# Matmuls without a reader at the start and at four seams of an eight-phase float32 network on one core

**Profiler page.** The page is one execution under the profiler, slowest core; times in us unless marked ns, Lnnn a source line. Parts: engine busy times, 40 slices in busy tenths (PEclk is TensorE's granted clock), DMA queues, the critical chain, the costliest instruction groups (busy, mean ns, idle before and its releaser), DMA issues.

```text
span 1415.4 us, 28198 instructions
## 1 busy us (share of the span) xinstructions
PE 1361.8 (96%) x10866; PEld 1184.5 (84%) x10866; DVE 986.9 (70%) x1543; ACT 779.7 (55%) x1298; POOL 9.3 (1%) x23
## 2 busy tenths in 40 slices
PE   7989999999999999999999999999999998999997
PEld 7978887778888889877888887888889987888886
DVE  6986628977666677667766667766676855876665
ACT  6456646766555576335655556555556633655454
POOL 0000000000000000000000000000000000000000
PEclk9999999999999999999999999999999999999999
DMA  8723463246655555203555554655545401465651
GB/s 297 294 90 107 164 225 122 72 149 208 197 197 183 185 172 167 72 4 126 191 205 179 194 196 172 202 197 180 188 163 184 142 11 49 164 221 178 195 197 54
DMA packets 62790, 229.82 MB, mean 162 GB/s; under 512 B 7009, under 2 KB 7265, under 8 KB 62449
## 3 DMA queue, kind: packets, MB, share of 16 engines
q1 hardware_dynamic: 60912, 220.23, 46.1%
q0 software_dynamic: 1792, 8.37, 1.7%
HBM read 227.53 MB, written 1.05 MB: 161 GB/s over the span
## 4 chain that ended last, share of the span: by engine, by line
PE 87%; DVE 5%; ACT 4%; issue 2%; DMA 0%; DVEq 0%; SPq 0%; ACTq 0%
PE PS L804 22%; PE PS L1137 22%; PE PS L1158 17%; PE PS L1140 12%; PE PS L793 1%; PE PS L783 1%; PE PS L1350 1%; PE PS L1344 1%; PE PS L953 1%; ACT w_hi L1539 1%; DVE x_res L1995 1%; PE PS L884 1%; DVE w_lo L2069 1%; PE PS L1312 1%; ACT arena L1601 1%
## 5 line engine op out<-in xcount | busy, mean ns | idle before, releaser
L1137 PE MATMUL PS<-hT_both,w_hi 128*128 128x512 f32 x1376 | 342.7, 391 | 0.0
L1137 PEld LDWEIGHTS PS<-hT_both,w_hi 128*128 128x128 f32 x1376 | 252.5, 188 | 48.6
L804 PE MATMUL PS<-hT_both,w_hi 128*128 128x256 f32 x1392 | 256.6, 286 | 2.0 <-DVE w_lo L2069 0.9
L804 PEld LDWEIGHTS PS<-hT_both,w_hi 128*128 128x128 f32 x1392 | 218.4, 193 | 6.7 <-issue 5.3
L2352 DVE TENSOR_TENSOR w_lo<-weight_ring,w_hi 128x1024 fp32r<-128x1024 f32 x176 | 207.1, 1218 | 2.4 <-ACT w_hi L1772 2.4
L1140 PEld LDWEIGHTS PS<-hT_both,w_lo 128*128 128x128 f32 x1376 | 187.7, 190 | 13.4
L804 PE MATMUL PS<-hT_both,w_lo 128*128 128x256 f32 x696 | 197.4, 284 | 0.0
L1140 PE MATMUL PS<-hT_both,w_lo 128*128 128x256 f32 x1376 | 191.8, 282 | 0.0
L2358 DVE TENSOR_TENSOR w_lo<-weight_ring,w_hi 128x1024 fp32r<-128x1024 f32 x88 | 107.8, 1225 | 104.7 <-ACT w_hi L1781 104.7
L1772 ACT ACTIVATE w_hi<-weight_ring 128x1024 fp32r<-128x1024 f32 x176 | 175.2, 1043 | 0.0
L2069 DVE TENSOR_TENSOR w_lo<-weight_ring,w_hi 128x1024 fp32r<-128x1024 f32 x107 | 125.9, 1219 | 44.5 <-ACT w_hi L1539 44.4
(11 more groups left out here) (312 smaller groups left out, 1816.1 us busy)
## 6 DMA issues: line engine op xcount, KB each, us to landing
weight_ring<-in_stream SPq DMA_DIRECT2D x411, 512.0 KB, 4.4
norm_gain<-in_gains_in POOLq DMA_DIRECT2D x8, 512.0 KB, 4.2
consts<-in_csts POOLq DMA_DIRECT2D x1, 1864.0 KB, 9.3
arena<-in_taps_in SPq DMA_DIRECT2D x4, 384.0 KB, 3.6
arena<-in_bias_in POOLq DMA_DIRECT2D x1, 1152.0 KB, 11.7
x_res<-in_x_in SPq DMA_DIRECT2D x2, 512.0 KB, 3.7
lora<-in_lora_in POOLq DMA_DIRECT2D x2, 512.0 KB, 3.7
x_out<-yT SPq DMA_DIRECT2D x2, 512.0 KB, 2.7
```

Source lines behind the costliest of these rows:

```text
L804: ins = pe.matmul(out, w[a], x[b], start=(start and i == 0), stop=(stop and i == 2))
L1137: pe.matmul(PS[:, b, :], Wh[:, u, k, :], HT2[:, k], start=(k == 0), stop=(k == KT - 1), skip_group_check=True)
```

**Starting point.**

| | us |
|---|---|
| median of three runs | 1420.32 (1416.9 to 1421.79) |
| the profiled execution | 1417.31 |
| its span, first to last instruction | 1415.4 |
| TensorE matmuls busy | 1361.8 (96%) |
| VectorE busy | 986.9 (70%) |
| ScalarE busy | 779.7 (55%) |
| mean granted TensorE clock | 0.995 |

**Reference program.**

```python
# first block, layer 0 ("even") and layer 1 ("odd")
h = _rmsnorm(x, norm_g[layer])
proj = h @ w_in                      # even: conv and MoBA attention; odd: NSA and window attention
x = x + y @ w_out[layer]
# second block, l = 0, 1
x = x + 0.5 * swiglu(rms_norm(x, ffn1_norm[l]), ...)   # 1024 -> 2816 -> 1024
x = x + mixed @ w_out[l]             # RWKV-7 and retention on rms_norm(x, mix_norm[l]) @ w_in[l]
x = x + 0.5 * swiglu(rms_norm(x, ffn2_norm[l]), ...)
# at the end
return rms_norm(x, final_norm)
```

**Modification.** Nothing is removed or moved. TensorE gets 95 more matmuls, all through a new helper `kept_warm`, that multiplies a 128x128 tile by itself into the first 128 columns of PSUM bank 7. Nobody reads the result; the transposes or the products that use the bank later begin their own accumulation.

- Before its wait for `head_loaded` TensorE now waits for `zeros_made` and then makes 32 of them on the cleared tile `hidv`.
- Phases 3 and 6 (the mixers, each behind a feed-forward): 18 on the identity ahead of the first wait for `xn_made`.
- Phase 5 (a feed-forward behind a feed-forward): 5 ahead of each wait for `xn_made` but the first, 15 in all.
- Phase 1 (the odd layer): 12 ahead of the wait for the third piece, (t, half) = (1, 0).

```diff
         @block.tensor
         def _(pe):
+            def kept_warm(count, square):
+
+                for _ in range(count):
+                    pe.matmul(PS[:, 7, 0:P], square, square, start=True, stop=True)
+
+            pe.wait_ge(sem("zeros_made"), 1)
+            kept_warm(32, hidv.rearrange("p a b c d -> p (a b c d)")[:, 0:P])
             pe.wait_ge(sem("head_loaded"), HEAD)
+
             def tile_ready(tile):
...
             def transposes_in(n):
 
+                after_ffn = n > 0 and PHASES[n - 1][0].startswith("ffn")
+                if after_ffn and not late(n):
+                    kept_warm(18, ident)
                 for t in range(NTT):
                     for half in range(2):
+                        if after_ffn and late(n) and (t, half) != (0, 0):
+                            kept_warm(5, ident)
+                        elif PHASES[n][0] == "odd" and (t, half) == (1, 0):
+                            kept_warm(12, ident)
                         pe.wait_ge(sem("xn_made"), 4 * n + 2 * t + half + 1)
```

**Estimate beforehand.** TensorE, busy 96% of the span, was taken to bound the kernel. Terms 0.5 + 0.35 + 1.4 + 1.0 + 0.4 = +3.7 us on 1417.31 gave 1421.0, plus 1.2 for clock falls 1422.2; full range 1416.5 to 1427.

**Outcome.** The changed kernel takes 1422.43 us in the median of 19 runs (1420.58 to 1428.58), the kernel before 1417.75 in 19 runs of the same comparison (1415.43 to 1421.79). The profiled execution took 1423.77, with a span of 1422.0.

What follows compares the result with a forecast made beforehand.

Steps and rivals of the forecast that it cites:

- Price of a filler: On TensorE, each filler is two passes: 0.22 us at full clock, 0.427 us at half clock.
- the fillers fit: Rival at all filler places: one pass each (0.11 us), so they fit the idle time; 1416.5 with the spread; chance 0.12.
- The start: Kernel start: 32 fillers end at 12.1, w_lo part begins at 15.6 against 15.12: +0.5 us, bounds -0.5 to +1.3.
- Seams 3 and 6: Into the two mixers: 18 fillers outlast the idle time, +1.4 us at the first, +0.4 at the second, saving a fall.
- Seam 5: Feed-forward behind a feed-forward: three batches of 5 fillers between the transposes, last copy later by +1.0 us.
- Seam 1: Odd layer: 12 fillers take 2.64 us and end at 156.1, last copies end at 158.0: +0.35 us.
- A fall costs 1.0 us: Second mixer's seam before the change: the clock fell, 4.94 us against 3.91 in the first mixer; fillers save 1.0.
- Nothing later gives it back: All added time, +3.7 us, lies on TensorE's chain and stays to the end of the kernel.
- How it stands to the median: Whole kernel: profiled execution 3.0 us below the median 1420.32, read as spared clock falls; 1.2 kept, difference +0.13%.
- Falls rule the before: Rival at four covered seams: ordinary executions fall at all; fillers save 4.1, cost 4.7; 1421 to 1422; chance 0.18.
- Zeros don't raise the clock: Rival at the start: fillers on zeros count as idle, +6.1 us there; 1427.8 with the spread; chance 0.12.

Runs made afterwards that it cites:

- e1: The kernel before with only the 32 fillers at the start: ratio 1.0017 (1.0007 to 1.0027) to before.
- e12: The kernel before with only 20 fillers at the start, none elsewhere: ratio 1.0017 (1.0005 to 1.0029) to before.
- e3: The kernel before with only the 3 x 5 fillers of phase 5 and the odd layer's 12: ratio 1.0009 (0.9999 to 1.0018) to before.
- e7: The kernel before with 95 tiny matmuls (32 output rows, one column, on zeros) at the start: ratio 1.0018 (1.0007 to 1.0029) to before.
- e4: The changed kernel with counts cut to 20 at the start, 9 per mixer, 8 odd layer, 1, 3, 3 in phase 5: ratio 1.0001 to before.
- e2: The kernel before with only the 18 fillers ahead of each mixer (phases 3 and 6): ratio 1.0011 (1.0000 to 1.0022) to before.

**Why the prediction was right, and where it wasn't.**

The time of the changed kernel, 1422.2 foreseen, is 1422.43. That the two agree to 0.2 us is partly luck: 1.2 us of the forecast stood for falls that I read out of the median of three runs, and in the result the odd stage and the mixers stand in their place. That the change would stay within 0.3% was the likeliest case (0.65) and didn't happen; slower had 0.27. Step by step:

- *Price of a filler.* Right: two records each, 0.213 us apart at the start until the clock rose, 0.11 apart behind it and at the seams. The rival "the fillers fit" is out by the record count. (Its own sum was off: 1417.31 + 0.29 - 1.0 - 1.0 is 1415.6, not 1415.3.)
- *The start.* Right for the profiled executions: rise of the clock at 7.74 (7.8 foreseen), transposes at 12.19 (12.1), w_lo part at 15.57 (15.6). By its own profile +0.45, as foreseen. The step that failed is the frame: the profiled execution of before had one of the latest rises, so an ordinary one is some 0.5 us better, and e1 showed 2.4 us for the start alone, in part by a lower mean clock later on, for which I had given no place.
- *Seams 3 and 6.* +1.38 and +0.36 in the first profile, foreseen +1.4 and +0.4; in two more profiles the same to 0.01. *Seam 5:* +0.94, foreseen +1.0. *Seam 1:* +0.25, foreseen +0.35. Sum of the five terms 3.4, foreseen 3.7.
- *A fall costs 1.0 us.* Right: 8.51 to 8.70 against 7.58 at eight of the ten seams into mixers that had one, and 0.8 at the two others (e1 and e12, seam 6).
- *"Nothing later gives it back."* Right on the whole, but something later adds to it. Terms that the sum lacked: the odd stage +0.6, by a fall near 250 that all five profiles of kernels with the full set of places and full durations showed, and one of the nine others; the mixers +1.4 in all by means. The first is luck or effect: five of five leaves little to luck, but neither e1 (the start alone) nor e3 (which has the odd layer's 12) shows it, and I can't name how it would come about. The second stays open too, as e7 doesn't fit the one theory left. The first mixer's stage alone grew by 2.1 us in the first profile, more than any term of the sum, though only by 0.3 and 0.8 in the two others.
- *How it stands to the median.* This failed, and it decides the sign. I took 1420.32, the median of three runs, as the level of before and read the 3.0 us between it and the profiled execution as falls. With 19 runs the median is 1417.75, and the profiled execution (1417.31) was an ordinary one. The sum against the profiled execution, 1421.0, is +0.26%; had I left it at that and given the outcomes around it, slower would have had near half of the chance.
- *Rivals.* "Falls rule the before" is half true: two profiles of before show one fall each at the four seams, not four, so they repay 1.0 of the 4.4 that the seams and the start cost. "Zeros don't raise the clock" is out: the fillers from 2.42 on zeros had the clock up at 7.74. The Trainium skill, "TensorE: Matmul & The Clock Gate", "Part 1: The HAM clock gate", has it by how busy the engine is, and in this the trace agrees, since the fillers on zeros raised it. But busy isn't what the profile calls busy: in e7 190 passes of one column ran without a gap from 2.42 to 12.7, and the clock rose only at 17.27, 4.6 us after the first transposes.

**What to carry to other kernels.**

Matmuls that only keep the clock up make nothing late as long as they end before the work that TensorE waits for is ready; count them in passes (two for plain float32), at the clock that they run at, against the idle time of that very gap. Beyond this each one is paid in full, and a gap of 2.3 us, behind which a fall of about 1.0 us came in 10 of 14 cases, is worth 0.7 us on average at most. Even those that fit won nothing here: with all places filled (e4) the kernel came out even, and with 20 at the start alone (e12) it was 2.4 us slower. Look, too, at where a profiled execution stands among its runs: two of those here were the fastest of ten and eleven. Judge effects of this size against 20 runs of both kernels, since three runs put the level 2.6 us wrong here.

**What the runs showed of the hardware.**

An engine that the profile calls busy can still lose the clock. The odd layer's fall in the changed kernel came behind a stretch that was busy throughout; its first 2.1 us were mostly products of 64 rows by 15 columns, the rest wider ones (windows):

```profile
246.67:250.08 3.41, 3.41 (x38) 2.93 (x39) 3.24 (x11) 1.86 (x8) 0.00 (x0) 1.00 0.60 208
250.08:253.49 3.41, 3.41 (x20) 3.08 (x17) 3.24 (x10) 1.70 (x5) 0.00 (x0) 0.50 0.00 0
```

The same products ran in e3 without a fall. And a short idle time can lose it: a fall came behind 2.33 us idle, with thin bursts of transposes after it, at 10 of the 14 seams 3 and 6 without fillers in the seven profiles that have them.

Transposes raise the clock as products do. In e2, whose start is that of before, it rose at 12.29, when TensorE had run nothing but transposes (timeline):

```profile
9.19 3.44 PE L792 MATMUL PS<-consts,arena 128*128 128x128 f32 x16 [9.19 <-DVE arena L2037]
12.76 1.29 PE L802 MATMUL PS<-hT_both,w_hi 128*128 128x256 f32 x8
```

The record of the clock counts the time before its first entry as 1.00, so that the start's low clock is only to be seen in the distances between matmuls.
